# Four of six modulation vectors summed by GpSimd inside the first projection, and masks made there

### Which function is being tuned?

```python
mod_lat = (silu(c) @ w_mod + b_mod)          # c: (1, 1024), w_mod: (1024, 6 * 1024)
mod_ctx = (silu(c_ctx) @ w_mod + b_mod)
sh1, sc1, g1, sh2, sc2, g2 = split(mod_lat, 6)
csh1, csc1, ... = split(mod_ctx, 6)
h_lat = rmsnorm(x, norm1_g) * (1 + sc1) + sh1
h_ctx = rmsnorm(ctx, norm1_g) * (1 + csc1) + csh1
cols_lat, cols_ctx = h_lat @ w_in, h_ctx @ w_in      # first projection
... two recurrent mixers on the columns (masks are used here) ...
x = x + g1 * (mixed @ w_out)
h2 = rmsnorm(x, norm2_g) * (1 + sc2) + sh2
x = x + g2 * moe(h2)
... second block, then the output ...
```

### What does the change do?

`modulation` now makes only the first two vectors (PARTS = 1: eight loads of 1 MB instead of 24). `make_constants` keeps the identity, the head-sum matrix and the ones; the remaining masks are made by `make_masks`, which GpSimd runs at the start of `project_first`. The other four vectors are made in `project_first` in two blocks of 2048 columns. The sync engine loads 128x512 pieces of `w_mod` (256 KB), two per projection step from step 8 of each half, in a ring of two buffers; GpSimd multiplies each by the silu value of its partition and adds it to an accumulator, one of four per block, whose first partition had been set to the bias. TensorE then sums over the partitions by a product with a column of ones, ScalarE copies the sums out of PSUM and four stores send them to `mods`. The first block's sums are made and copied at the start of the second half, before the norm and the transposes, the second's at the end of the stage. The vectors are made for the latent tokens alone.

```diff
--- before.py
+++ after.py
@@ -139,10 +139,11 @@
         "hg_from": sb("hg_from", [P, 2, P]),
         "upto": sb("upto", [P, P]),
         "ones": sb("ones", [P, P]),
+        "act_c": sb("act_c", [P, KD, 2]),
     }
 
 
-def make_constants(nc, pool, c):
+def mask_makers(nc, pool):
 
     def keep(ap, pattern, base, mult, op=ALU.is_ge):
 
@@ -156,21 +157,35 @@
         keep(view, [[-size, P // size], [0, size]], 0, 1)
         keep(view, [[size, P // size], [0, size]], size - 1, -1)
 
-    for name in ("ident", "eye"):
-        nc.gpsimd.memset(c[name][:], 0.0)
-    for name in ("headsum", "hg_from", "upto", "ones"):
+    return keep, same
+
+
+def make_constants(nc, pool, c):
+
+    keep, same = mask_makers(nc, pool)
+    nc.gpsimd.memset(c["ident"][:], 0.0)
+    for name in ("headsum", "ones"):
+        nc.gpsimd.memset(c[name][:], 1.0)
+    pool.drain()
+    nc.gpsimd.affine_select(out=c["ident"][:, :], in_=c["ident"][:, :], pattern=[[-1, P]],
+                            compare_op=ALU.not_equal, fill=1.0, base=0, channel_multiplier=1)
+    same(c["headsum"][:, :], HEAD)
+    pool.drain()
+
+
+def make_masks(nc, pool, c):
+
+    keep, same = mask_makers(nc, pool)
+    nc.gpsimd.memset(c["eye"][:], 0.0)
+    for name in ("hg_from", "upto"):
         nc.gpsimd.memset(c[name][:], 1.0)
     nc.gpsimd.memset(c["rw_mask"][:, 0:2], 1.0)
     nc.gpsimd.memset(c["rw_mask"][:, 2:8], 0.0)
-    pool.drain()
-    nc.gpsimd.affine_select(out=c["ident"][:, :], in_=c["ident"][:, :], pattern=[[-1, P]],
-                            compare_op=ALU.not_equal, fill=1.0, base=0, channel_multiplier=1)
...
@@ -193,17 +208,16 @@
     pool.drain()
 
 
-def modulation(nc, consts, c, c_ctx, w_mod, b_mod, mods):
+def modulation(nc, consts, act_c, c, c_ctx, w_mod, b_mod, mods):
 
 
 
 
 
     GROUPS, APART, RING = 4, 32, 8
-    PARTS = N_MOD * D // (GROUPS * BANK)
+    PARTS = 1
     with Stage(nc, "mod") as st:
         cond = st.sb("cond", [P, 2, KD])
-        act_c = st.sb("act_c", [P, KD, 2])
         w = st.sb("w", [P, RING, GROUPS, BANK])
         bias, res = st.sb("bias", [P, PARTS, BANK]), st.sb("res", [P, PARTS, BANK])
         ps = st.psum("ps", [P, 2, GROUPS, BANK])
@@ -216,7 +230,7 @@
             return slice(g * APART, g * APART + n)
 
         def of_group(ap, g):
-            return ap.rearrange("o (q g n) -> o q g n", q=PARTS, g=GROUPS)[:, :, g, :]
+            return ap[:, 0:PARTS * GROUPS * BANK].rearrange("o (q g n) -> o q g n", q=PARTS, g=GROUPS)[:, :, g, :]
 
         @block.sync
         def _(sp):
@@ -267,7 +281,7 @@
                     nc.vector.tensor_tensor(res[rows(g), q], ps[rows(g), q % 2, g, :], bias[rows(g), q], ALU.add).then_inc(out_ready, 1)
 
 
-def project_first(nc, consts, x, cx, mods, norm_g, w, par, rw, hg):
+def project_first(nc, consts, act_c, w_mod, b_mod, x, cx, mods, norm_g, w, par, rw, hg):
 
 
 
@@ -306,6 +320,11 @@
         cols, taps = st.sb("cols", [P, QT, 8]), st.sb("taps", [P, QT, 3, 9])
         lb = st.sb("lb", [P, QT, 4, 2])
         reset = st.sb("reset", [P, 2, HALF])
+        LATER, RING, BLOCKS = 4, 2, 2
+        acc, later_w, summed = st.sb("acc", [P, LATER, BANK]), st.sb("later_w", [P, RING, BANK]), st.sb("summed", [P, BANK])
+        cleared, biased, w_taken, sums_made, sums_copied, sums_sent = (
+            st.sem(n) for n in ("cleared", "biased", "w_taken", "sums_made", "sums_copied", "sums_sent"))
+        later_loaded = [st.sem(f"later_loaded{u}") for u in range(RING)]
         tot, htot = st.sb("tot", [P, 2, RC]), st.sb("htot", [P, 2, HC])
         ms = st.sb("ms", [P, 2, 4])
         ps = st.psum("ps", [P, 2, 2, BANK])
@@ -484,6 +503,24 @@
                     here, there = latent(n)
                     sp.dma_start(hg["g"][channels(n), there], xv[:, 1, here]).then_inc(plain_sent[1], 16)
 
+            def later_bias(block):
+                sp.wait_ge(cleared, block + 1)
+                sp.dma_start(acc[0:1, :, :], b_mod[0:1, (block + 1) * 2 * D:(block + 2) * 2 * D].rearrange("o (g n) -> o g n", g=LATER))\
+                    .then_inc(biased, 16)
+
+            def later_weights(m):
+                block, k, g = m // (KD * LATER), m // LATER % KD, m % LATER
+                first = (block + 1) * 2 * D + g * BANK
+                if m >= RING:
+                    sp.wait_ge(w_taken, m - RING + 1)
+                sp.dma_start(later_w[:, m % RING, :], w_mod[0, k * P:(k + 1) * P, first:first + BANK]).then_inc(later_loaded[m % RING], 16)
+
+            def later_store(block):
+                sp.wait_ge(sums_copied, block + 1)
+                for g in range(LATER):
+                    first = (block + 1) * 2 * D + g * BANK
+                    sp.dma_start(mods[0:1, first:first + BANK], summed[32 * g:32 * g + 1, :]).then_inc(sums_sent, 16)
+
             for s in range(N + 11):
                 if s == 0:
                     rows_x(0, 0)
@@ -508,6 +545,16 @@
                 if s + 3 < N:
                     weights(s + 3)
                 stores(s)
+                if s == PER + 2:
+                    later_store(0)
+                block, pair = s // PER, s % PER - 8
+                if block < BLOCKS and pair == -1:
+                    later_bias(block)
+                elif block < BLOCKS and 0 <= pair < KD * LATER // 2:
+                    for m in range(2):
+                        later_weights(block * KD * LATER + 2 * pair + m)
+            later_store(1)
+            sp.wait_ge(sums_sent, 16 * BLOCKS * LATER)
             for d in range(2):
                 sp.wait_ge(fac_sent[d], 80 * NN)
                 sp.wait_ge(h_sent[d], 80 * NN)
@@ -516,14 +563,41 @@
             sp.wait_ge(bonus_sent, 16 * NN)
             sp.wait_ge(gate_sent, 16 * NN)
 
+        @block.gpsimd
+        def _(pool):
+            for block in range(BLOCKS):
+                if block:
+                    pool.wait_ge(sums_made, block)
+                nc.gpsimd.memset(acc[:], 0.0).then_inc(cleared, 1)
+                if block == 0:
+                    make_masks(nc, pool, consts)
+                pool.wait_ge(biased, 16 * (block + 1))
+                for k in range(KD):
+                    for g in range(LATER):
+                        m = (block * KD + k) * LATER + g
+                        pool.wait_ge(later_loaded[m % RING], 16 * (m // RING + 1))
+                        nc.gpsimd.tensor_scalar(later_w[:, m % RING, :], later_w[:, m % RING, :], act_c[:, k, 0:1], None, ALU.mult)
+                        pool.drain()
+                        nc.gpsimd.tensor_tensor(acc[:, g, :], acc[:, g, :], later_w[:, m % RING, :], ALU.add).then_inc(w_taken, 1)
+                    pool.drain()
+
         @block.tensor
         def _(pe):
+            def later_sums(block):
+                pe.wait_ge(w_taken, (block + 1) * KD * LATER)
+                for g in range(LATER):
+                    op = nc.tensor.matmul(aux[32 * g:32 * g + 1, 1, 1, :], consts["ones"][:, 0:1], acc[:, g, :], start=True, stop=True)
+                op.then_inc(sums_made, 1)
+
             def turn(half):
                 if half:
                     pe.wait_ge(aux_act, 5 * QT)
                     pe.wait_ge(aux_dve, 2 * QT)
+                    later_sums(0)
                 for j, (src, idx) in enumerate(sources[half]):
                     t, size = half * NT + j, src.shape[0]
+                    if half and j == 1:
+                        pe.wait_ge(sums_copied, 1)
                     if j >= NT - 2:
                         early(half * PER + j - (NT - 2))
                     pe.wait_ge(y_made, t + 1)
@@ -612,6 +686,9 @@
                     pe.wait_ge(aux_act, 5 * n + 4)
                     pe.wait_ge(prod_made, n + 1)
                     job(7 * n + 6, consts["headsum"][:, :], b("sq"))
+            pe.wait_ge(aux_act, 5 * NN)
+            pe.wait_ge(aux_dve, 2 * NN)
+            later_sums(1)
 
         @block.scalar
         def _(act):
@@ -669,8 +746,18 @@
                 nc.scalar.activation(hh(inc), hh(inc), ACT.Exp)
                 nc.scalar.activation(hh(last), hh(last), ACT.Exp).then_inc(h_exps[d], 1)
 
+            def later_copies(block):
+                act.wait_ge(sums_made, block + 1)
+                if block:
+                    act.wait_ge(sums_sent, 16 * block * LATER)
+                for g in range(LATER):
+                    op = nc.scalar.copy(summed[32 * g:32 * g + 1, :], aux[32 * g:32 * g + 1, 1, 1, :])
+                op.then_inc(sums_copied, 1)
+
             act.wait_ge(eps_made, 1)
             for s in range(N):
+                if s == PER:
+                    later_copies(0)
                 if s in (0, PER):
                     norm(s // PER)
                 if s == 2:
@@ -758,6 +845,7 @@
                     gla_factors(n, 0)
                 elif kind == "g":
                     gla_factors(n, 1)
+            later_copies(1)
 
         @block.vector
         def _(dve):
...
```

(6 more changed lines are left out.)

### What did one profiled run look like?

The page is one execution under the profiler, slowest core; times in us unless marked ns, Lnnn a source line. Parts: engine busy times, 40 slices in busy tenths (PEclk is TensorE's granted clock), DMA queues, the critical chain, the costliest instruction groups (busy, mean ns, idle before and its releaser), DMA issues. The chain is left out here.

```text
span 3871.4 us, 90008 instructions
## 1 busy us (share of the span) xinstructions
PE 3345.4 (86%) x33247; PEld 2266.4 (59%) x33247; DVE 2378.2 (61%) x4426; ACT 1905.9 (49%) x2993; POOL 819.2 (21%) x1094
## 2 busy tenths in 40 slices
PE   4899799768888697879989999999699999788699
PEld 0899799656666475633323333333277778566577
DVE  1688688745566475537767767777376663066631
ACT  0576577645565243217757667776322221066520
POOL 4000000045666100522212222222223233100000
PEclk7999899879999698989999999999899999899899
DMA  8354534432232437669899999953734222366352
GB/s 317 77 168 155 163 127 145 163 85 58 61 78 63 159 101 251 117 231 324 244 297 347 347 352 358 319 156 78 232 78 134 71 82 93 111 146 138 107 179 76
DMA packets 574271, 657.02 MB, mean 170 GB/s; under 512 B 117216, under 2 KB 481440, under 8 KB 570768
## 3 DMA queue, kind: packets, MB, share of 16 engines
q1 hardware_dynamic: 548576, 564.59, 45.9%
q0 software_dynamic: 25216, 86.62, 9.1%
q10 hardware_dynamic: 48, 0.05, 0.0%
HBM read 489.41 MB, written 161.74 MB: 168 GB/s over the span
## 5 line engine op out<-in xcount | busy, mean ns | idle before, releaser
L2598 PE MATMUL routed_p_gu<-routed_fixed,routed_x 128*32 128x512 f32 x3840 | 571.3, 599 | 0.0
L2598 PE MATMUL routed_p_gu<-moe_exp_w,routed_x 128*32 x1280 | 570.3, 599 | 0.7 <-DVE routed_fixed L2713 0.7
L2713 DVE COPY routed_fixed<-moe_exp_w 128x1024 f32 x640 | 400.4, 684 | 62.5 <-DMA moe_exp_w<-in_exp_w_up_dram 51.5
L2652 ACT COPY routed_fixed<-moe_exp_w 128x1024 f32 x320 | 331.9, 1046 | 157.7 <-PE routed_p_y L2613 78.7
L544 PE MATMUL front_ps<-front_a_high,front_w_high 128*128 128x320 f32 (+1 forms) x1120 | 364.6, 326 | 16.3 <-DVE front_w_low L797 13.4
L544 PE MATMUL front_ps<-front_a_low,front_w_high 128*128 128x320 f32 (+1 forms) x1120 | 355.2, 317 | 0.0
L544 PE MATMUL front_ps<-front_a_high,front_w_low 128*128 128x320 f32 (+1 forms) x1120 | 355.1, 317 | 0.0
L2598 PEld LDWEIGHTS routed_p_gu<-moe_exp_w,routed_x 128*32 128x32 f32 x1280 | 135.2, 111 | 355.6 <-issue 355.6
L3602 PE MATMUL pre_ps<-pre_a_high,pre_w_high 128*128 128x512 f32 x720 | 288.3, 400 | 13.9 <-ACT pre_xb L3755 6.9
L2665 ACT COPY routed_fixed<-routed_wd 128x1024 f32 x240 | 235.2, 1043 | 125.7 <-PE routed_p_gu L2598 79.4
L2613 PE MATMUL routed_p_y<-routed_wd,routed_hT 128*32 x640 | 289.5, 595 | 5.1 <-ACT routed_fixed L2665 5.1
(11 more groups left out here) (539 smaller groups left out, 7480.7 us busy)
## 6 DMA issues: line engine op xcount, KB each, us to landing
moe_exp_w<-in_exp_w_gate_dram SPq DMA_DIRECT2D x64, 1024.0 KB, 12.2
moe_exp_w<-in_exp_w_up_dram SPq DMA_DIRECT2D x64, 1024.0 KB, 16.3
routed_wd<-in_exp_w_down_dram SPq DMA_DIRECT2D x64, 1024.0 KB, 15.1
front_wt<-in_w_in_dram SPq DMA_DIRECT2D x70, 512.0 KB, 4.4
mod_w<-in_w_mod_dram SPq DMA_DIRECT2D x24, 1024.0 KB, 18.2
pre_wt<-in_w_in_dram SPq DMA_DIRECT2D x44, 512.0 KB, 4.0
rw_abrk<-front_rb SPq DMA_DIRECT2D x64, 320.0 KB, 5.0
rwmix_src<-rw_abrk SPq DMA_DIRECT2D x80, 192.0 KB, 2.5
```

The costliest lines, as they stand in the source:

```text
L2598: op = nc.tensor.matmul(p_gu[spot(s), :], x[:, b % 2, k, spot(s)], w, start=(k == 0), stop=(k == KD - 1))
L2652: nc.scalar.copy(fixed[:, place_of(b, c), 0, :], wgu[:, bass.ds(e % WS, 1), c * D:(c + 1) * D].rearrange("p o n -> p (o n)"))\
L2713: op = nc.vector.tensor_copy(fixed[:, place_of(b, c), s - 1, :], wgu[:, bass.ds(es[s] % WS, 1), c * D:(c + 1) * D].rearrange("p o n -> p ( ...
```

### What were the times without the change?

| | |
|---|---|
| median of 3 runs | 3884.26 us (3869.37 to 3884.33) |
| the profiled execution | 3873.17 us, span 3871.4 us |
| TensorE busy in the span | 3345.4 us (86%) |
| VectorE busy | 2378.2 us (61%) |
| ScalarE busy | 1905.9 us (49%) |
| GpSimd busy | 819.2 us (21%) |
| mean granted TensorE clock | 0.933 |

### What happened to the run time?

New time over old: 1.0088, so slower.

The changed kernel took 3910.14 us (median of 4 executions, 3896.11 to 3913.09) against 3878.06 us of the kernel before on the same occasion: a ratio of 1.0088, 95% interval 1.007 to 1.0105. It is slower by 0.88%, where 23 us (0.6%) faster was forecast. The profiled execution of the changed kernel took 3896.11 us (span 3894.4 us), 23 us above the profiled one of the kernel before; it was the fastest of its four, so the traces show about 23 of the 32 us.

The account below looks back on a forecast made before the run. Loads were taken to bound modulation; in the projection, with TensorE busy 283.2 of 290 us, moved work would be mostly hidden. Terms -39 + 6 + 2 + 8 = -23 us gave 3861 us, range 3840 to 3888.

Parts of the forecast that it names:

- Modulation without 16 of its 24 loads, 39 us won: Modulation stage: loads set the pace at 2.43 us each; with 16 of 24 gone, its barrier comes 39 us earlier.
- Making the masks in the projection: Projection: the masks leave the modulation stage for an idle GpSimd; no separate cost in the sum.
- The turn to the second half, 6 us lost: Before the second half's norm: ScalarE waits for four sums (3.4 us), four copies (2.84), then a square (1.1); about 6 us.
- The sums and stores at the end, 2 us: End of the projection stage: the second block's sums and stores cost 2 us.
- GpSimd's price, 3 us a piece from 729 ns for 128x256: Projection: 1.5 us per 128x512 operation, 3 us per piece; two pieces fit in a step of about 8.5 us.
- The rival named in the forecast: Projection: pieces over twice the estimate, weights held back 2 us in 32 steps, 3917 us; slower by over 0.5%: 0.12.
- GpSimd and VectorE slowing each other, 8 us: Projection: both working on SBUF may slow both; VectorE's 62 us slack in 290 takes most, 8 us allowed.

### Why was the prediction wrong?

The kernel became slower, 1.0088 of the time before (1.007 to 1.0105), for two causes. The larger: GpSimd's multiplies and adds on tiles in SBUF stretch VectorE's operations beside them (the split of a weight tile took up to 2.34 us instead of 1.23), and VectorE, filled up, then holds up TensorE. That cost 51.8 us: with GpSimd's arithmetic left out and all its loads kept, the projection took 644.2 us from its first to its last product instead of 696.0 (641.9 before the change). It ate the 43 us that the shorter modulation stage had won. The second: 64 bytes more in the constant tiles moved the tiles of all later stages, and the loads of the expert weights ran slower; the kernel before with nothing but those 64 bytes took 1.0032 of its time, and the changed kernel with the same 64 bytes given back behind the projection 1.0044 instead of 1.0088.

- Modulation without 16 of its 24 loads, 39 us won: right, with 40.3 us at the last sum of that stage (69.4 us before, 29.1 changed) and 43.0 us at the first projection product. Making the masks in the projection cost nothing visible there.
- The turn to the second half, 6 us lost: right. From VectorE's last bonus product (421.46 us before, 404.61 changed) to its first reciprocal of the norm (424.36 and 412.72) it now took 8.1 us instead of 2.9, 5.2 us more: ScalarE waits for TensorE's sums and copies them before its first square. The terms were each too large: the four sums took 1.9 us where 3.4 was forecast, the four copies 2.3 us where 2.84 was; and the forecast's 3.4, 2.84 and 1.1 us make 7.3, so that its "about 6" leaves out the square.
- The sums and stores at the end, 2 us: nearly right. From the last projection product to the first of the mixer it took 35.8 us instead of 34.6.
- GpSimd's price, 3 us a piece from 729 ns for 128x256: too low. It was 3.8 us, the multiply 2.2 and the add 1.6, with least values of 1.56 and 1.26 us. Two pieces still fitted in a step. The rival named in the forecast, over 6 us a piece and a sync engine that holds back the projection's weights, did not happen: the sync engine did wait 61.4 us for GpSimd over the projection, but VectorE's wait for ScalarE's rounded weights fell from 58.6 to 49.1 us. In the changed kernel with the adds but no multiplies the sync engine waited 18.2 us for GpSimd and the projection lost 40.8 us; with the multiplies but no adds it waited 23.8 us and the projection lost 13.9.
- GpSimd and VectorE slowing each other, 8 us, since VectorE had 62 us of slack in 290: this step failed. The cost was 51.8 us. The mechanism was named, but sized by an average: the slack was to take most of it and took little. GpSimd's arithmetic made VectorE's operations 70.9 us longer in all (581.5 us busy instead of 510.6 without it), and 51.8 of these came through. Where the pieces ran, VectorE was filled up: 95.3 us busy in 100, with TensorE down to 85.6. The loss in TensorE is 37 us more of idling and 15 us more of its own busy time (617.5 us instead of 602.7), as the mean granted clock over the projection fell from 0.96 to 0.94 while TensorE idled more. Why the idle time of VectorE elsewhere could not be used is argued, not shown: it lies between dependent operations of ScalarE, VectorE and TensorE. The Trainium skill, in GPSIMD Engine Reference, section 1 (Specifications), lists GpSimd's SBUF interfaces as shared with VectorE, with contention for VectorE instructions that have two SBUF inputs or run in a two-port mode. By that, the trace agrees for most of VectorE's operations: the weight split, with two SBUF inputs, went from at most 1.23 to at most 2.34 us, while the bonus product, with one input in PSUM, stayed at 0.81 to 0.82 us, also where it ran beside GpSimd. The chunk scan, with two SBUF inputs as well, kept its median of 1.48 us, since GpSimd was idle beside most scans; its longest was 1.84 us, and 2.58 us with GpSimd's adds alone. How much is lost depends on GpSimd's operation: the longest weight split was 1.68 us beside multiplies alone and 2.33 us beside adds alone.
- No term for the stages behind the projection: this step was missing. The change of a tile's lifetime, which looks like plumbing in the diff, cost 13 to 14 us in the routed experts' stage (985.4 us instead of 971.7; 984.9 in the kernel before with the 64 bytes alone, 971.5 in the changed kernel without them).

The balance of the two traces: 43.0 us won ahead of the projection, 54.1 lost in it (51.8 by GpSimd's arithmetic, 2.3 by all else, less than the turn's 5.2 us by itself), 13.7 lost in the routed experts, and 1.9 us won in the remaining stages, which is 22.9 us in all. The medians differ by 32 us, and the other 9 us are in no trace, since the profiled execution of the changed kernel was the fastest of its four. By medians, about half of the 0.88% is what GpSimd's arithmetic costs beyond what the shorter modulation wins, since 0.44% stays when the 64 bytes are given back; the other half is near the 0.32% that the 64 bytes cost the kernel before by themselves. The three ratios come from two occasions, each against the kernel before run beside it.

Which of the addresses matters (the ring of expert weights, the tiles of the down projection or others), and whether another multiple than 64 bytes would do harm, was not tried. The Trainium skill, in DMA: Bandwidth & Descriptors, section How a descriptor splits into AXI transactions, says of what a descriptor reads that, where it does not start 256B-aligned, its first transaction starts at the 256 B boundary below, and the bytes before the start still cost time. What moved here is the place in SBUF that the loads write to, and no run here shows the addresses, so whether anything of this kind is the mechanism stays open.

### What carries over to other kernels?

An idle GpSimd was no free engine beside a busy VectorE: before moving elementwise work there, count how many of VectorE's operations read two SBUF tiles, and take the price from the steps in which they overlap, not from VectorE's idle share of the stage. Here GpSimd's add, with two SBUF inputs, cost far more than its multiply, with one (40.8 us for 108.3 us of its time against 13.9 for 135.8, one execution of each); whether this holds for other operations was not tried. And after any change to tiles that live across stages, look at the stages that the diff doesn't touch: a shift of 64 bytes in SBUF changed the rate of their loads, and a scoped allocation of the shared tile avoided it.

### What was not expected of the hardware?

- VectorE's subtraction of 128x1024 took 1.22 us alone and up to 2.34 us beside GpSimd; the convolution's median rose from 616 to 809 ns. A chunk scan of 128x640, two SBUF inputs as well, took 1.48 us alone and up to 2.58 us beside GpSimd's adds.
- A microsecond of GpSimd's add (two SBUF inputs) lengthened the projection by 0.38 us, one of its multiply (one input) by 0.10 us. The longest weight split was 2.33 us beside adds alone and 1.68 us beside multiplies alone.
- Tiles that start 64 bytes later took the full DMA queues from 351 and 352 GB/s to 338 and 337 at the same busy share (1.06 and 1.05), and the routed experts' stage from 971.7 to 984.9 us, with no instruction changed.
